# x transposes into the state product's PSUM bank, and weights loaded behind the group's inputs

## The edit

The x transposes are written to `pm[3]` instead of `pm[0]`, and ScalarE copies x out of `pm[3]`. Ahead of them TensorE waits for VectorE's read of the previous group's `pm[3]` (`y_step`, its second count in that group) instead of `h_added`; in the first group it waits for neither. The wait for `h_added` moves to just before the scan's products. On the SyncE queue, the load of the weight tile of two groups ahead moves behind the four loads of the group's own inputs.

```diff
             def load_group(c, last=False):
                 for g in range(GROUPS):
                     b, u = g % 2, c * 2 + g // 2
-                    if not (last and g >= 2):
-                        c2, g2 = c if g < 2 else c + 1, (g + 2) % GROUPS
-                        load_w(sp, main_tile(c2, g2), cols_of(MAIN[g2], c2))
                     sp.wait_ge(summed[b], u + OPEN)
...
                     sp.dma_start(zg[b], z_t[:, 4 * g:4 * g + 4, tok]).then_inc(group_in[b], 16)
...
+                    if not (last and g >= 2):
+                        c2, g2 = c if g < 2 else c + 1, (g + 2) % GROUPS
+                        load_w(sp, main_tile(c2, g2), cols_of(MAIN[g2], c2))
                     if g % 2 == 0:
...
-                act.activation(xt, pm[0][:], ACT.Copy).then_inc(x_copied, 1)
+                act.activation(xt, pm[3][:], ACT.Copy).then_inc(x_copied, 1)
...
                 dense(pe, main_tile(c, g), parts=(0,))
                 pe.wait_ge(group_in[b], (u + 1) * 64)
-                pe.wait_ge(h_added, n + 1)
+                if not first:
+                    pe.wait_ge(y_step, n * 4 - 2)
                 for k in range(4):
-                    tr = pe.transpose(pm[0][:, k * P:(k + 1) * P], xg[b][:, k, :], ident[:])
+                    tr = pe.transpose(pm[3][:, k * P:(k + 1) * P], xg[b][:, k, :], ident[:])
...
                 pe.wait_ge(bsc_read, n * 2 + 1)
+                pe.wait_ge(h_added, n + 1)
                 pe.matmul(pm[3][:], cg, hT[:, g, :], start=True, stop=True)
```

## The program it belongs to

```python
xdt = xf * dtf[..., None]
seg = cs[:, :, :, None] - cs[:, :, None, :]
lmat = jnp.exp(jnp.where(mask, seg, -jnp.inf))
scores = jnp.einsum('bclgn,bcsgn->bclsg', cf, bf)
y_diag = jnp.einsum('bclsgh,bcsghp->bclghp', scores[..., None] * lmat, xdt)
decay = jnp.exp(cs[:, :, -1:] - cs)
st = jnp.einsum('bclgn,bclghp->bcghpn', bf, xdt * decay[..., None])
total = jnp.exp(cs[:, :, -1])
...
    return tot[..., None, None] * h + s, h
...
y_off = jnp.einsum('bclgn,bcghpn->bclghp', cf, h_prev) * jnp.exp(cs)[..., None]
y = (y_diag + y_off).reshape(bt, nc * q, H, P)[:, :L]
```

## Where the time went without the edit

| what | before |
| --- | --- |
| time, median of 3 runs | 2117.96 us (2115.17 to 2118.31) |
| profiled execution, its own time | 2115.46 us |
| its span, first to last instruction | 2113.3 us |
| TensorE matmul busy | 1987.7 us (94%) |
| VectorE busy | 1220.9 us (58%) |
| GpSimd busy | 964.1 us (46%) |
| ScalarE busy | 811.8 us (38%) |
| the scan's stretch, 980 to 1525 us: TensorE busy | 525.64 of 545.00 us |
| the same stretch: VectorE busy | 448.21 us |

### One profiled run, no edit

The page is one execution under the profiler, slowest core; times in us unless marked ns, Lnnn a source line. Parts: engine busy times, 40 slices in busy tenths (PEclk is TensorE's granted clock), DMA queues, the critical chain, the costliest instruction groups (busy, mean ns, idle before and its releaser), DMA issues.

```text
span 2113.3 us, 40546 instructions
## 1 busy us (share of the span) xinstructions
PE 1987.7 (94%) x13954; PEld 1898.0 (90%) x13954; DVE 1220.9 (58%) x2038; ACT 811.8 (38%) x1508; POOL 964.1 (46%) x600
## 2 busy tenths in 40 slices
PE   3799999999999999895999999999979999999998
PEld 2799999999999999885889898989869999999986
DVE  6444544544544444494888888888762456664333
ACT  6344444444433333331556666666521202100021
POOL 5687887888777777291111111111032322333800
PEclk9999999999999999997999999999989999999999
DMA  4133323333312121246556656656485688654221
GB/s 132 53 109 106 104 99 114 100 105 114 97 53 80 51 68 51 89 129 192 186 181 200 201 180 193 201 181 208 148 280 160 193 288 229 233 179 139 71 100 71
DMA packets 343394, 299.47 MB, mean 142 GB/s; under 512 B 19416, under 2 KB 305736, under 8 KB 342274
## 3 DMA queue, kind: packets, MB, share of 16 engines
q1 hardware_dynamic: 268930, 201.14, 31.6%
q10 hardware_dynamic: 74410, 97.68, 13.7%
HBM read 222.50 MB, written 76.49 MB: 141 GB/s over the span
## 4 chain that ended last, share of the span: by engine, by line
PE 83%; DVE 6%; issue 6%; POOL 2%; DMA 2%; ACT 1%; ACTq 0%; SPq 0%; POOLq 0%; DVEq 0%
PE pm L1755 29%; PE acc L211 29%; PE acc L1755 8%; PE pm L1949 5%; PE pm L1850 3%; DVE arena L1480 2%; POOL wlo L797 2%; PE pm L1851 1%; PE pm L1848 1%; PE pm L1896 1%; PE pm L1879 1%; PE pm L1831 1%; PE pm L1843 1%; PE pm L1819 1%; DVE arena L1484 1%
## 5 line engine op out<-in xcount | busy, mean ns | idle before, releaser
L211 PE MATMUL acc<-uhi,whi 128*128 128x344 f32 x1560 | 519.8, 333 | 26.0 <-POOL wlo L797 21.7
L211 PE MATMUL acc<-ulo,whi 128*128 128x344 f32 x1560 | 500.5, 321 | 0.0
L211 PE MATMUL acc<-uhi,wlo 128*128 128x344 f32 x1560 | 500.1, 321 | 0.0
L737 POOL TENSOR_TENSOR blo<-wraw,bhi 128x512 fp32r<-128x512 f32 x240 | 343.2, 1433 | 154.7 <-ACT bhi L842 154.7
L797 POOL TENSOR_TENSOR wlo<-raw,whi 128x1024 fp32r<-128x1024 f32 x48 | 127.9, 2675 | 507.0 <-ACT whi L1001 507.0
L211 PEld LDWEIGHTS acc<-uhi,whi 128*128 128x128 f32 x1560 | 295.5, 189 | 35.2 <-issue 34.9
L211 PEld LDWEIGHTS acc<-uhi,wlo 128*128 128x128 f32 x1560 | 295.0, 189 | 7.9 <-issue 7.7
L211 PEld LDWEIGHTS acc<-ulo,whi 128*128 128x128 f32 x1560 | 295.1, 189 | 0.0
L1755 PE MATMUL pm<-slo,bhi 128*128 128x258 f32 x960 | 272.2, 284 | 0.0
L1755 PE MATMUL pm<-shi,bhi 128*128 128x258 f32 x960 | 271.8, 283 | 0.0
L1755 PE MATMUL pm<-shi,blo 128*128 128x258 f32 x960 | 271.7, 283 | 0.0
(11 more groups left out here) (310 smaller groups left out, 4220.3 us busy)
## 6 DMA issues: line engine op xcount, KB each, us to landing
wraw<-in_w_in SPq DMA_DIRECT2D x80, 512.0 KB, 4.7
raw<-in_w_in SPq DMA_DIRECT2D x33, 512.0 KB, 4.2
stage<-s_g SPq DMA_DIRECT2D x32, 516.0 KB, 4.9
arena<-s_cs SPq DMA_DIRECT2D x32, 512.0 KB, 5.2
s_g<-stage ACTq DMA_DIRECT2D x24, 516.0 KB, 2.8
s_xbc<-room ACTq DMA_DIRECT2D x24, 512.0 KB, 2.7
raw<-in_w_mem_kv SPq DMA_DIRECT2D x16, 512.0 KB, 3.9
arena<-s_xbc SPq DMA_DIRECT2D x32, 256.0 KB, 4.3
```

The source lines that it names most:

```text
L211: mm = pe.matmul(out, w[r][:, k, :], a[:, k, c0:c0 + n], start=k == 0 and s == 0, stop=k == KT - 1 and s == 2)
L737: pool.tensor_tensor(slot(blo, j), source_of(b, j), slot(bhi, j).bitcast(F32), ALU.subtract).then_inc(b_split, 1)
```

## Measured

The kernel takes 2096.4 us (median of 4 runs, 2094.89 to 2098.18), against 2118.14 us before (4 runs, 2115.17 to 2119.08): 21.7 us less, a ratio of 0.99 with a 95% interval of 0.9883 to 0.9917. The profiled executions lie closer together, with spans of 2113.3 us before and 2095.6 us after.

What follows compares the result with a forecast made beforehand. It took TensorE, nearly always busy in the 32 scan groups, as the bound. Waits of 17.2 + 1.4 = 18.6 us were the ceiling; it took off 18 us: 2118 - 18 = 2100 us, range 2095 to 2110.

Steps and rivals of the forecast that it cites:

- Why the addition was late: Scan groups: GpSimd's split collides with VectorE's state scaling, which takes 2.86 us, so the addition ends at 1108.86, transposes start 1109.00.
- 17.2 + 1.4 = 18.6 us: Scan: the most the change could gain, from TensorE's wait for the addition plus its wait for the group's own loads.
- The 17.2 us: Scan, x transposes: TensorE's wait for VectorE's addition in 17 groups, 1.1 us at most, on the path setting the end.
- The first group's wait for its own loads: Scan: TensorE's wait for a group's own loads adds 1.4 us, once.
- the loop through VectorE and ScalarE: Scan: decayed scores ready 1.37 us before TensorE's product; some 0.3 us left after the gain, so nearly all wait stays gone.
- the split slipped onto another operation: Scan: the state scaling may slip out of the collision with GpSimd's split, and another VectorE operation into it; no size given.
- The later weights: Scan: weights land later behind the group's loads, but no wait for them shows; ScalarE and GpSimd have idle time beforehand.
- a loss to about 2123 us by a later split: Scan: delayed split stretches VectorE operations by 2.18 us per group; 0.15 us more in each of 32; slower's chance 0.04.

## Looking back

### Why the prediction was right

**The main cause.** The kernel gained 21.7 us because TensorE's x transposes no longer wait for VectorE's addition of the state's contribution. That wait showed as 17.2 us of idle time in 17 of the 32 groups. With the bank and its wait changed alone, the kernel took 2098.38 us against 2119.19 us, and the wait was gone; with the order of the loads changed alone, it took 2116.98 us, and the wait was still 17.2 us.

**Why the addition was late.** The prediction said that GpSimd's split of the weights (the subtraction that gives their low part) runs against VectorE's scaling of the running state, an operation shortly ahead of the addition, and stretches it from 0.68 to 2.86 us. This is shown: with the split held until the addition, the bank and the order as before, the scaling took 0.68 us in all 32 groups and the kernel 2098.72 us. Changing the bank and moving the collision are two ways to the same gain. The Trainium skill, "SBUF — State Buffer", section "Who interferes with whom", says that a VectorE instruction with two SBUF inputs contends with a GpSimd instruction that reads SBUF, and that the later one blocks. The trace before agrees: the scaling that started 0.09 us behind the split ended 0.55 us behind the split's end, and in another group one that started 0.39 us ahead of it took 0.68 us.

**The size: two terms too small.** The forecast took 18 us off the time, out of a sum of 17.2 + 1.4 = 18.6 us that it wrongly called a ceiling.

- The 17.2 us are TensorE's idle time alone. A group that waited lost more. The chain of the kernel before, through a group that waited and one that didn't (start, us, what; L1851 is the last scan product, L211 the dense product, L1831 the x transposes):

```profile
1103.24 0.93 PE pm L1851 x2
...
1109.00 0.63 PE pm L1831 x4
...
1109.96 7.57 PE acc L211 x48
...
1120.99 0.91 PE pm L1851 x2
1121.91 3.77 PE acc L211 x24
1125.68 0.44 PE pm L1831 x4
...
1126.45 3.60 PE acc L211 x23
```

  From the end of its last scan product to the second of the dense product's three token ranges, the group that waited took 1109.96 - 1104.17 = 5.79 us, and the other 1126.45 - 1121.91 = 4.54 us. That is 1.25 us for a wait of 1.08 us. Idle time is counted from the end of the matmul before; in the group that didn't wait, the first transpose started 0.16 us ahead of that end (1125.52 against 1125.68), and this overlap is lost too. Over 17 such groups, 17 x (1.25 - 1.08) = 2.9 us were left out. Measured from the first x transpose to the last, the scan got 19.6 us shorter (531.1 to 511.5 us). Beside it stands 17.2 + 2.9 = 20.1 us less the 1.2 us paid back in four groups (below), 18.9 us; where the other 0.7 us come from is not shown, and the 1.25 us were read from one group.
- The first group's wait for its own loads showed 1.4 us of idle time; the order of the loads gave 2.0 us between the first split and the first transposes in the traces, and 2.2 us as a time when changed alone.

19.6 + 2.0 = 21.6 us, beside the 21.7 us measured. That they meet so closely is partly luck. The interval of the ratio allows 17.6 to 24.8 us, so that the times alone do not tell 18 from 21.6. The two profiled executions are only 17.7 us apart, since after the change the scan began 3.2 us later and the part behind the last x transposes took 594.3 us instead of 593.6.

**What could have taken it back.** The prediction asked whether the loop through VectorE and ScalarE would hold TensorE instead. It expected that loop's decayed scores, the operand of the scan's products, to be ready about 0.3 us before TensorE needs them, and so hardly anything to be lost. This step named the wrong place. In a group of the trace after in which the scaling was stretched to 2.85 us, the previous group's normalised y was late. It comes from ScalarE (L1051), and TensorE's y transposes (L1819) wait for it:

```profile
1112.28 0.71 ACT L1051 ACTIVATE arena<-arena 128x512 f32<-128x512 f32 x1
...
1113.13 0.63 PE L1819 MATMUL pm<-ident,arena 128*128 128x128 f32 x4
```

It ended at 1112.99 us, and the y transposes started at 1113.13 us. The x transposes of the next group came 16.79 us after this group's own (1104.79 to 1121.58 in the chain), against 16.47 us in a group without (1022.46 to 1038.93): 0.32 us were paid back where a margin had been expected. Four groups show such a loss, 1.2 us in all. It stayed small because such groups became rarer: the scaling was stretched in 17 of the 32 groups before and in 6 after, as the split slipped onto another operation, which the prediction held possible.

**The later weights.** The weight loads, now queued behind the group's own inputs, land later, 5.6 us after their issue instead of 4.2 us in the median, and no engine waits for them inside the scan beyond its start. The prediction had that right; the risk it named, a loss to about 2123 us by a later split, didn't come.

### What to carry to other kernels

Ask of a wait which result the engine needs and which it only meets because of where its own output goes: here a move to a bank that is read earlier took a delayed VectorE chain off TensorE's path. When one operation of a line has two durations, find the engine that runs beside the long ones; moving that other operation may give the same gain as cutting the dependency. And price a removed wait by the distance between two fixed points of the stage with and without it (here 1.25 us), not by the idle time alone (1.08 us).

### What was not expected of the hardware

With the bank changed alone, and with the split held, the two token ranges of the dense product behind the first group's wait for its loads took 8.69 and 8.61 us, with a mean granted clock of 0.82 and 0.83 of full speed from 991 to 1000.5 us: for about 3.4 us the clock was at its lower level, 1.2 GHz, and for the rest at 2.4 GHz. Before the change, behind a wait for the same loads, they took 7.56 us at 1.00. From the first group's x transposes to the second's it was 17.83 us in both slower kernels and 16.27 us before, about 1.6 us more, once.

TensorE had been busy for 6.49 and 6.80 us of the 13 us from 978 to 991 us in the slower two, and for 8.87 us in the kernel before. After the whole change it was busy for only 7.11 us there, yet the clock was 1.00 from 991 us on. The idle time just ahead of the x transposes was 1.9 and 1.8 us in the slower two and 1.4 us before; after the whole change there was none. Which part of this history decides was not tried.
